# Router of a mixture of experts: logits in four column groups, ranks, slots and dispatch tile by tile, the first gather begun with the first tile

## The chip, the cores and the metric

The kernel runs on one core of one Trainium2 chip. The metric is the device time of one execution in microseconds (us); lower is better. All data are float32. In the traces one float32 matrix product of the code appears as two TensorE instructions ("passes" below), and one transpose as one.

## The reference

256 tokens of width 1024 go through two layers: sliding-window attention and a dense SwiGLU, then a pooling mixer and a top-2-of-8 expert SwiGLU, then a last RMSNorm. The part that the change touches:

```python
def moe_swiglu(h, w_router, w_gate, w_up, w_down):
    t = h.reshape(B * S, D)
    logits = jnp.dot(t, w_router, preferred_element_type=jnp.float32)
    top_val, top_idx = lax.top_k(logits, TOP_K)          # 2 of 8
    gates = jax.nn.softmax(top_val, axis=-1)
    combine = jnp.sum(jax.nn.one_hot(top_idx, N_EXPERTS) * gates[..., None], axis=1)
    for e in range(N_EXPERTS):
        out = out + combine[:, e:e + 1] * swiglu(t, w_gate[e], w_up[e], w_down[e])
```

## The kernel before

The five engines run hand-written instruction streams, in the order of the code, and meet at counting semaphores (`then_inc` raises one, `wait_ge` waits for a value). Tokens lie in T = 2 tiles of P = 128. Weights arrive by the transfer queue of SyncE (SP) into a ring of six buffers; in the expert stage each of the 8 experts has 12 chunks of 3.67 MB (4 of gate, 4 of up, 4 of down), and SP sends a chunk off once TensorE has done with the chunk that was in its buffer. Expert 0's first six chunks are sent earlier, the last of them behind the pooling mixer's last product.

The stretch of the change lies between the pooling mixer and expert 0:

- TensorE: `map_groups(t, half)` (L1196) makes a half tile of the mixer's output. `raw_transposes(t)` (L1210) transposes the new residual of a tile, 8 blocks, once VectorE has added its halves (`add_mix`, L751). `logits(t)` (L1218) has the 128 x 128 token block stationary and streams the 8 columns of the router, 8 products. Then ranks by a triangular matrix and counts by ones (L1236 to L1242), `keep_busy` transposes that nobody reads (L1180), and `gather(0, 0)` (L1251), which picks expert 0's tokens (up to 96) with a 0/1 matrix: 8 blocks x 2 tiles. Then two register loads of flags (L1346), and expert 0's gate product (L1321).
- An expert holds 64 tokens in its base part (L1321) and up to 32 more in an overflow part (L1302), which runs or not by a flag in a register. For expert 0's first gate chunk the overflow follows the base part at once, which the code calls `apart`.
- ScalarE: per tile `norm(3, t)` (sum of squares L477, root L479) and two copies of the transposes to SBUF (`rT`, L544).
- VectorE: `add_mix`, `norm(3, t)` (reciprocal L623 and scaling to `nrm` L624), then per tile copy of the logits, maximum, indices, `pick` and `mask` (L766 to L772); then for both tiles together the slots (L776, L779) and the 0/1 matrix `disp` (L790); then the counts, order of the experts and flags (L821 to L844, `flags_ready`), and `keep_xg` (L630), which scales the gathered tokens into `xg`.

## Time and profile before

| | us |
|---|---|
| three runs, median (lowest to highest) | 1188.87 (1187.67 to 1188.97) |
| the profiled execution | 1187.06 |
| its span, first to last instruction | 1185.2 |
| TensorE busy in it | 1155.3 |
| from the end of the mixer's last product to expert 0's first product | 346.92 to 358.35 |

The span is what the trace shows; 1.86 us of the execution's time lie outside it. The page gives busy time by engine and by slice, the chain of waits gives what ended last, the timelines give single instructions, and a table of stretches gives busy time, granted clock and transfers side by side. A share that is busy almost everywhere, as TensorE's here, is an average over stages; what a stage costs is read from the chain in that stage.

### The profile page before, as it was taken

To read this page: it belongs to the slowest core of one execution; us is meant where nothing else is said; L and a number is where in the kernel's file an instruction comes from. 1 tells how busy PE (TensorE), PEld (TensorE's weight loads), DVE (VectorE), ACT (ScalarE), POOL (GpSimd) and SP (SyncE) were. 2 spreads that over 40 slices of the span, in tenths; PEclk is the share of its full clock that TensorE was granted. 3 is DMA by queue.
4 is the path that set the end of the run, shared out by engine and by line. 5 is a ranking of instruction groups with operands and counts; after the bars stand their busy time and mean duration, and the time that the engine had idled before them with its cause. 6 is when DMAs were issued, how large, how long until landed. Compare 5 with 4: busy or idle time off the path is not lost.

```text
span 1185.2 us, 15075 instructions
## 1 busy us (share of the span) xinstructions
PE 1155.3 (97%) x6514; PEld 557.3 (47%) x6515; DVE 190.6 (16%) x382; ACT 129.3 (11%) x280; POOL 15.3 (1%) x52
## 2 busy tenths in 40 slices
PE   8999999999999999999999999999999999999995
PEld 7647888874474342344333335333333533333331
DVE  2642000000042120110121011011101102110102
ACT  1352000010031110000111000011100001010002
POOL 1300000000000000000000000000000000000000
PEclk9999999999999999999999999999999999999998
DMA  8434046536655799999999999999999999999992
GB/s 303 196 123 197 2 176 251 233 140 245 247 232 235 322 402 364 417 431 429 429 431 430 392 429 429 431 431 427 426 433 431 427 430 429 433 427 427 432 430 98
DMA packets 18838, 402.93 MB, mean 340 GB/s; under 512 B 3264, under 2 KB 3264, under 8 KB 4032
## 3 DMA queue, kind: packets, MB, share of 16 engines
q1 hardware_dynamic: 18752, 401.67, 80.7%
q8 instruction: 68, 1.11, 0.4%
q14 instruction: 18, 0.15, 0.0%
HBM read 400.61 MB, written 1.05 MB: 339 GB/s over the span
## 4 chain that ended last, share of the span: by engine, by line
PE 89%; DMA 7%; DVE 2%; ACT 1%; issue 0%; SPq 0%; DVEq 0%; ACTq 0%
PE bank L1321 31%; PE bank L1413 13%; PE bank L1122 13%; PE bank L1302 8%; PE bank L1156 6%; PE bank L1434 4%; DMA ring<-moe_w_up 3%; DMA ring<-moe_w_down 3%; PE bank L1080 2%; PE bank L1024 2%; PE bank L1281 1%; PE bank L1263 1%; PE bank L1000 1%; PE bank L1251 1%; PE bank L1286 1%; PE bank L1379 1%
## 5 line engine op out<-in xcount | busy, mean ns | idle before, releaser
L1321 PE MATMUL bank<-ring,arena 128*64 128x448 f32 x2048 | 391.3, 540 | 1.5 <-DMA ring<-moe_w_up 1.2
L1321 PEld LDWEIGHTS bank<-ring,arena 128*64 128x64 f32 x2048 | 145.1, 137 | 246.6 <-issue 244.6
L1413 PE MATMUL bank<-ring,arena 128*64 128x512 f32 x896 | 199.0, 599 | 6.6 <-DMA ring<-moe_w_down 4.8
L1122 PE MATMUL bank<-ring 128*128 128x256 f32 (+1 forms) x768 | 152.8, 362 | 0.0
L1122 PEld LDWEIGHTS bank<-ring 128*128 128x128 f32 x768 | 136.0, 190 | 17.0 <-issue 0.5
L1413 PEld LDWEIGHTS bank<-ring,arena 128*64 128x64 f32 x896 | 64.2, 138 | 129.8 <-issue 120.4
L1302 PE MATMUL bank<-ring,arena 128*32 128x448 f32 x1024 | 99.7, 541 | 0.0
L1156 PE MATMUL bank<-ring,arena 128*128 128x512 f32 x176 | 75.7, 592 | 0.0
L877 DVE TENSOR_TENSOR arena<-bank,arena 128x448 f32<-128x448 f32 x32 | 20.0, 625 | 334.6 <-PE bank L1321 334.6
L1302 PEld LDWEIGHTS bank<-ring,arena 128*32 128x32 f32 x1024 | 31.5, 110 | 66.6 <-issue 66.6
L1156 PEld LDWEIGHTS bank<-ring,arena 128*128 128x128 f32 x176 | 33.4, 190 | 41.7 <-issue 41.6
L1434 PE MATMUL bank<-ring,arena 128*32 128x512 f32 x448 | 51.8, 594 | 0.0
L564 ACT ACTIVATE arena<-bank 128x448 f32<-128x448 f32 x32 | 17.4, 544 | 296.8 <-PE bank L1321 296.8
L927 DVE COPY arena<-bank 64x512 f32<-64x512 f32 x8 | 5.6, 694 | 234.2 <-PE bank L1413 234.2
L722 DVE TENSOR_TENSOR arena<-bank,arena 128x256 f32<-128x256 f32 x22 | 9.3, 425 | 139.5 <-ACT arena L536 139.5
L1434 PEld LDWEIGHTS bank<-ring,arena 128*32 128x32 f32 x448 | 14.0, 110 | 36.9 <-issue 36.9
L1024 PE MATMUL bank<-ring 128*64 128x256 f32 x256 | 28.5, 381 | 0.0
L1080 PE MATMUL bank<-ring 128*128 128x512 f32 x64 | 28.5, 595 | 0.0
L536 ACT ACTIVATE arena<-bank 128x256 f32<-128x256 f32 x22 | 8.4, 384 | 141.5 <-PE bank L1122 141.5
L599 ACT ACTIVATE arena<-bank 64x512 f32<-64x512 f32 x8 | 4.7, 592 | 174.1 <-PE bank L1413 174.1
L570 ACT ACTIVATE arena<-bank 64x448 f32<-64x448 f32 x16 | 8.7, 541 | 133.6 <-PE bank L1302 133.6
L1024 PEld LDWEIGHTS bank<-ring 128*64 128x64 f32 x256 | 18.1, 137 | 9.6 <-issue 0.8
(161 smaller groups left out, 530.3 us busy)
## 6 DMA issues: line engine op xcount, KB each, us to landing
ring<-moe_w_gate SPq DMA_DIRECT2D x32, 3584.0 KB, 22.4
ring<-moe_w_up SPq DMA_DIRECT2D x32, 3584.0 KB, 27.2
ring<-moe_w_down SPq DMA_DIRECT2D x32, 3584.0 KB, 28.0
ring<-ffn_w_gate SPq DMA_DIRECT2D x2, 3072.0 KB, 10.1
ring<-ffn_w_up SPq DMA_DIRECT2D x2, 3072.0 KB, 10.2
ring<-ffn_w_down SPq DMA_DIRECT2D x2, 3072.0 KB, 14.5
ring<-ffn_w_gate SPq DMA_DIRECT2D x2, 2560.0 KB, 13.7
ring<-ffn_w_up SPq DMA_DIRECT2D x2, 2560.0 KB, 19.3
```

What stands on the lines that cost most here:

```text
L564: nc.scalar.activation(sil[:, j % 2, :], bank[2 * (j % 2)][:, 0:FJ], ACT.Silu).then_inc(sil_ready, 1)
L877: nc.vector.tensor_tensor(hid[:, js], bank[2 * (j % 2) + 1][:, 0:FJ], sil[:, j % 2, :], ALU.mult).then_inc(hid_ready, 1)
L1000: last = mm(bank[7][:, t * KVW:t * KVW + KVW], hT[:, k, t * P:t * P + P], w[:, k, KVW:2 * KVW], start=k == 0, stop=k == KD - 1)
L1024: last = mm(bank[4 + 2 * m + i // 2][64 * b:64 * b + 64, (i % 2) * S:(i % 2) * S + S], w[:, k, c:c + HD], hT[:, k, :], start=k == 0, stop= ...
L1080: last = mm(bank[2 * t + h][:, :], oT[:, 4 * m + i, t * P:t * P + P], w[:, i, h * BANK:h * BANK + BANK], start=m == 0 and i == 0, stop=m = ...
L1122: last = mm(bank[u % 4][:, half * S + ts.start:half * S + ts.stop], w[:, k, f:f + P], hT[:, k, ts], start=k == 0, stop=k == KD - 1)
L1156: last = mm(bank[4 + 2 * t + h][:, :], aT[:, u + f, t * P:t * P + P], w[:, f, h * BANK:h * BANK + BANK], start=u + f == 0, stop=u + f == N ...
L1251: last = mm(bank[6 + k // 4][:, (k % 4) * CAP:(k % 4) * CAP + CAP], nrm[:, t, k * P:k * P + P], disp[:, t, side * CAP:side * CAP + CAP], s ...
L1302: last = mm(bank[4 + up][q:q + 32, 0:FJ], xg[:, k, side + BASE:side + CAP], w[:, k, h, :], start=k < 2, stop=k >= KD - 2)
L1321: last = mm(bank[2 * (j % 2) + up][64 * h:64 * h + 64, 0:FJ], xg[:, k, side:side + BASE], w[:, k, h, :], start=k == 0, stop=k == KD - 1)
L1413: last = mm(bank[2][64 * h:64 * h + 64, :], hg[:, i0 + i, half * BASE:half * BASE + BASE], w[:, i, h * BANK:h * BANK + BANK], start=d == 0 ...
L1434: last = mm(bank[3][q:q + 32, :], hgx[:, ii, half * EXT:half * EXT + EXT], w[:, ii % ID, h * BANK:h * BANK + BANK], start=half == 0 and ii ...
```

## The change

It makes the logits another way. The router's weights, scaled and padded to 32 columns (`wide`), are stationary, and the tokens stream through, 128 columns for each of the 8 blocks; the blocks go to the four groups of 32 columns in turn, so that four partial sums lie in four quarters of the partitions (`logit_parts`). VectorE copies them out (`fold_parts`), and one product with a 0/1 matrix `fold` adds the quarters and turns the tokens to the partitions (`logits`). VectorE takes maximum and indices straight from PSUM.

Ranks, slots and `disp` are made per tile. The slot keeps its offset of 1000, and `iota_f` holds 1000 and up to match it. The gather of expert 0 starts with tile 0's part (`first_gather`), and tile 1's part follows. ScalarE, not VectorE, scales tile 1 to `nrm`. Counts and flags come behind `keep_xg`, and TensorE waits for the flags and loads one behind the first gate product, where it loaded two ahead of it. `keep_busy` transposes fall from 14 to 3. GpSimd prepares `wide`, `cols8` and `fold` at the start of the program.

```diff
+        wide = part(arena, 7680, KD, 32)
+        cols8 = part(arena, 7936, NE)
+        fold = part(arena, 7944, NE)
+        lT = part(arena, 5632, T, P)
...
-            own.link(nc.gpsimd.tensor_copy(iota_f[:, :], iota_w[:, 0:CAP]))
+            own.step(nc.gpsimd.tensor_copy(cols8, iota_w[:, 0:NE]))
+            own.link(nc.gpsimd.iota(iota_i[:, 0:CAP], pattern=[[1, CAP]], base=1000, channel_multiplier=0))
+            own.link(nc.gpsimd.tensor_copy(iota_f[:, :], iota_i[:, 0:CAP]))
+            nc.gpsimd.memset(wide[:, :, :], 0.0).then_inc(wide_clear, 1)
+            own.link(nc.gpsimd.tensor_tensor(fold, ident[:, 0:NE], ident[:, 32:32 + NE], ALU.add))
+            for g in (64, 96):
+                own.link(nc.gpsimd.tensor_tensor(fold, fold, ident[:, g:g + NE], ALU.add))
...
+            norm(3, 0)
             for t in range(T):
-                norm(3, t)
...
                     act.wait_ge(tr_done, 4 * T + 2 * t + kh + 1)
                     nc.scalar.activation(rT[:, 4 * kh:4 * kh + 4, t * P:t * P + P],
                                          bank[2 * t + kh][:, :].rearrange("p (k s) -> p k s", k=4),
                                          ACT.Copy).then_inc(rT_ready, 1)
+            norm(3, 1)
+            act.wait_ge(nrm1_ready, 1)
+            nc.scalar.activation(nrm[:, 1, :], xres[:, 1, :], ACT.Copy,
+                                 scale=rstd[:, 1:2]).then_inc(nrm_ready, 1)
             preload(ACT.Exp)
             act.wait_ge(gap_ready, 1)
...
-            gained(router[:, :, :], router[:, :, :], 3 * KD, KD).then_inc(router_ready, 1)
+            dve.wait_ge(wide_clear, 1)
+            gained(wide[:, :, 0:NE], router[:, :, :], 3 * KD, KD).then_inc(router_ready, 1)
...
             norm(3, 0)
             add_mix(1, 1)
-            norm(3, 1)
...
-            cols8 = iota_f[:, 0:NE].rearrange("p (t e) -> p t e", t=1).broadcast_to([P, T, NE])
-            for t in range(T):
+            eight = cols8.rearrange("p (t e) -> p t e", t=1).broadcast_to([P, T, NE])
...
+            def fold_parts(t):
+                dve.wait_ge(parts_done, t + 1)
+                nc.vector.tensor_copy(lT[:, t, :], bank[4 + t][:, 0:P]).then_inc(lT_ready, 1)
...
+            def choose(t):
...
-                own.link(nc.vector.tensor_copy(lg[:, t, :], bank[4 + t][:, 0:NE]))
-                own.link(nc.vector.max(top[:, t, :], lg[:, t, :]))
-                own.link(nc.vector.max_index(topi[:, t, :], top[:, t, :], lg[:, t, :]))
+                lg = bank[4 + t][:, P:P + NE]
+                own.link(nc.vector.max(top[:, t, :], lg))
+                own.link(nc.vector.max_index(topi[:, t, :], top[:, t, :], lg))
...
-                    pick[:, t, :, :], cols8,
+                    pick[:, t, :, :], eight,
                     topi[:, t, 0:2].rearrange("p (j o) -> p j o", o=1).broadcast_to([P, T, NE]), ALU.is_equal))
                 nc.vector.tensor_tensor(mask[:, t, :], pick[:, t, 0, :], pick[:, t, 1, :],
                                         ALU.add).then_inc(mask_ready, 1)
-            dve.wait_ge(mask_ready, 2)
-            dve.wait_ge(rank_done, 1)
-            own.link(nc.vector.scalar_tensor_tensor(
-                out=slot[:, :, 0:NE], in0=bank[0][:, 0:T * NE].rearrange("p (t e) -> p t e", t=T),
-                scalar=1000.0, in1=mask[:, :, :], op0=ALU.add, op1=ALU.mult))
-            own.link(nc.vector.tensor_scalar(slot[:, :, 0:NE], slot[:, :, 0:NE], -1000.0, None, ALU.add))
...
+            def place(t):
+                dve.wait_ge(mask_ready, t + 1)
+                dve.wait_ge(rank_done, t + 1)
+                own.link(nc.vector.scalar_tensor_tensor(
+                    out=slot[:, t, 0:NE], in0=bank[t][:, 0:NE], scalar=1000.0, in1=mask[:, t, :],
+                    op0=ALU.add, op1=ALU.mult))
...
+            def first_dispatch(t):
+                nc.vector.tensor_scalar(disp[:, t, 0:CAP], iota_f[:, 0:CAP], slot[:, t, 0:1], None,
+                                        ALU.is_equal).then_inc((disp_part, disp_ready)[t], 1)
...
+            fold_parts(0)
+            choose(0)
+            fold_parts(1)
+            place(0)
+            first_dispatch(0)
+            dve.wait_ge(std_ready, 3 * T + 2)
+            nc.vector.reciprocal(rstd[:, 1:2], std[:, 1:2]).then_inc(nrm1_ready, 1)
+            choose(1)
+            place(1)
+            first_dispatch(1)
+            dve.wait_ge(nrm1_ready, 1)
...
-            dispatch(0, 0)
...
             own.link(nc.vector.tensor_tensor(gate2[:, :, 0], top[:, :, 1], top[:, :, 0], ALU.subtract))
             nc.vector.tensor_tensor(gate2[:, :, 0], gate2[:, :, 0], rstd[:, :], ALU.mult).then_inc(gap_ready, 1)
-            dve.wait_ge(rank_done, 2)
-            own.link(nc.vector.tensor_copy(cnt[:, :], bank[1][:, 0:NE]))
...
-            own.link(nc.vector.scalar_tensor_tensor(out=key[:, :], in0=iota_f[:, 0:NE], scalar=-1.0 / 16,
+            keep_xg(0, 0)
+            dve.wait_ge(rank_done, 3)
+            own.link(nc.vector.tensor_copy(cnt[:, :], bank[2][:, 0:NE]))
...
+            own.link(nc.vector.scalar_tensor_tensor(out=key[:, :], in0=cols8, scalar=-1.0 / 16,
...
             nc.vector.tensor_copy(flags[:, :], flagf[:, :]).then_inc(flags_ready, 1)
-            keep_xg(0, 0)
...
-            def raw_transposes(t):
...
-            def logits(t):
+            def raw_transposes(t, kh):
...
+                if kh == 0:
+                    pe.wait_ge(xh_ready, t + 1)
+                else:
+                    pe.wait_ge(x_ready, 2 * T + t + 1)
+                for k in range(4):
+                    c = (4 * kh + k) * P
+                    last = nc.tensor.transpose(bank[2 * t + kh][:, k * P:k * P + P],
+                                               xres[:, t, c:c + P], ident[:, :])
+                last.then_inc(tr_done, 1)
...
+            def logit_parts(t):
...
                 for k in range(KD):
                     if k % 4 == 0:
                         pe.wait_ge(rT_ready, 2 * t + k // 4 + 1)
-                    last = mm(bank[4 + t][:, 0:NE], rT[:, k, t * P:t * P + P], router[:, k, :],
-                              start=k == 0, stop=k == KD - 1)
-                last.then_inc(logits_done, 1)
+                    q = 32 * (k % 4)
+                    last = mm(bank[4 + t][q:q + 32, 0:P], wide[:, k, :], rT[:, k, t * P:t * P + P],
+                              start=k < 4, stop=k >= 4)
+                last.then_inc(parts_done, 1)
...
+            def logits(t):
+                pe.wait_ge(lT_ready, t + 1)
+                mm(bank[4 + t][:, P:P + NE], lT[:, t, :], fold, start=True, stop=True).then_inc(logits_done, 1)
...
+            def first_gather(t, ks):
+                for k in ks:
+                    last = mm(bank[6 + k // 4][:, (k % 4) * CAP:(k % 4) * CAP + CAP],
+                              nrm[:, t, k * P:k * P + P], disp[:, t, 0:CAP],
+                              start=t == 0 and k % 4 == 0, stop=t == 1 and k % 4 == 3)
+                    if t == 1 and k % 4 == 3:
+                        last.then_inc(gather_done, 1)
...
             map_groups(0, 0)
             map_groups(0, 1)
             map_groups(1, 0)
             pe.wait_ge(poolT_ready, 2 * T)
-            raw_transposes(0)
+            raw_transposes(0, 0)
+            raw_transposes(0, 1)
             map_groups(1, 1)
+            raw_transposes(1, 0)
             pe.wait_ge(router_ready, 1)
             pe.wait_ge(const_ready, 1)
+            logit_parts(0)
+            raw_transposes(1, 1)
...
-            raw_transposes(1)
-            keep_busy(4)
-            logits(1)
+            logit_parts(1)
             pe.wait_ge(tri_ready, 1)
             pe.wait_ge(mask_ready, 1)
-            mm(bank[0][:, 0:NE], upper[:, :], mask[:, 0, :], start=True, stop=True)
-            mm(bank[0][:, NE:2 * NE], ones[:, :], mask[:, 0, :], start=True, stop=False)
-            keep_busy(6)
+            mm(bank[0][:, 0:NE], upper[:, :], mask[:, 0, :], start=True, stop=True).then_inc(rank_done, 1)
+            logits(1)
+            keep_busy(3)
+            pe.wait_ge(nrm_ready, 3 * T + 1)
+            pe.wait_ge(disp_part, 1)
+            first_gather(0, range(6))
             pe.wait_ge(mask_ready, 2)
-            mm(bank[0][:, NE:2 * NE], upper[:, :], mask[:, 1, :], start=False, stop=True).then_inc(rank_done, 1)
...
-            mm(bank[1][:, 0:NE], ones[:, :], mask[:, 1, :], start=False, stop=True).then_inc(rank_done, 1)
-            keep_busy(4)
+            mm(bank[1][:, 0:NE], upper[:, :], mask[:, 1, :], start=False, stop=True).then_inc(rank_done, 1)
+            mm(bank[2][:, 0:NE], ones[:, :], mask[:, 0, :], start=True, stop=False)
+            mm(bank[2][:, 0:NE], ones[:, :], mask[:, 1, :], start=False, stop=True).then_inc(rank_done, 1)
+            first_gather(0, range(6, KD))
+            pe.wait_ge(nrm_ready, 3 * T + 2)
+            pe.wait_ge(disp_ready, 1)
+            first_gather(1, range(KD))
...
+                    if apart and not up:
+                        pe.wait_ge(flags_ready, 1)
+                        ext = flag(it + 1)
                     if apart:
...
                 if apart:
-                    return
+                    return ext
...
+                return ext
...
-                gate_up(it, 0, ext, looped)
+                ext = gate_up(it, 0, ext, looped)
...
...
-            gather(0, 0)
-            pe.wait_ge(flags_ready, 1)
             pe.wait_ge(zeros_ready, 1)
-            ext = flag(0)
+            ext = None
             for it in range(NE):
-                extp, ext = ext, flag(it + 1)
-                expert(it, extp, ext)
+                extp, ext = ext, flag(it + 1) if it else None
+                ext = expert(it, extp, ext)
```

Order of TensorE before, from the first tile's logits to the gather of expert 0 (one row is one kind of product with its count in the code):

```order
L1218 MATMUL bank<-router,arena 128x8 x8
L1210 MATMUL bank<-ident,xres 128x128 x8
L1180 MATMUL bank<-ident 128x128 x4
L1218 MATMUL bank<-router,arena 128x8 x8
L1236 MATMUL bank<-mask,arena 128x8
L1237 MATMUL bank<-mask,arena 128x8
L1180 MATMUL bank<-ident 128x128 x6
L1240 MATMUL bank<-mask,arena 128x8
L1241 MATMUL bank<-mask,arena 128x8
L1242 MATMUL bank<-mask,arena 128x8
L1180 MATMUL bank<-ident 128x128 x4
L1251 MATMUL bank<-disp,nrm 128x96 x16
```

and now, from the first tile's second half of the token transposes (which follow its first half and the mixer's last product) on:

```order
L1245 MATMUL bank<-ident,xres 128x128 x4
L1256 MATMUL bank<-arena 32x128 x8
L1245 MATMUL bank<-ident,xres 128x128 x4
L1262 MATMUL bank<-arena 128x8
L1256 MATMUL bank<-arena 32x128 x8
L1288 MATMUL bank<-mask,arena 128x8
L1262 MATMUL bank<-arena 128x8
L1216 MATMUL bank<-ident 128x128 x3
L1266 MATMUL bank<-disp,nrm 128x96 x6
L1295 MATMUL bank<-mask,arena 128x8
L1296 MATMUL bank<-mask,arena 128x8
L1297 MATMUL bank<-mask,arena 128x8
```

The products with 8 streamed columns have become products of 32 x 128, one product with `fold` stands behind each set, and six of the gather's sixteen products stand ahead of the second tile's ranks.

Order of VectorE before, from the second tile's logits on:

```order
L766 COPY lg<-bank 128x8
L767 MAX top<-lg 128x8
L768 MAX_INDEX topi<-top,lg 128x8
L769 TENSOR_TENSOR pick<-iota_f,topi 128x16
L772 TENSOR_TENSOR mask<-pick 128x8
L776 SCALAR_TENSOR_TENSOR slot<-bank,mask 128x2x8
L779 TENSOR_SCALAR slot<-slot 128x2x8
L790 TENSOR_SCALAR disp<-iota_f,slot 128x96 x2
L818 TENSOR_TENSOR gate<-top 128x2
L819 TENSOR_TENSOR gate<-gate,rstd 128x2
```

and now, from the copy of the second tile's partial sums on:

```order
L783 COPY arena<-bank 128x128
L799 SCALAR_TENSOR_TENSOR slot<-bank,mask 128x8
L804 TENSOR_SCALAR disp<-iota_f,slot 128x96
L813 RECIPROCAL rstd<-std 128x1
L788 MAX top<-bank 128x8
L789 MAX_INDEX topi<-top,bank 128x8
L790 TENSOR_TENSOR pick<-arena,topi 128x16
L793 TENSOR_TENSOR mask<-pick 128x8
L799 SCALAR_TENSOR_TENSOR slot<-bank,mask 128x8
L804 TENSOR_SCALAR disp<-iota_f,slot 128x96
```

The first tile's slots and `disp` have moved ahead of the second tile's choice, and the scaling of tile 1 (L624) is gone from VectorE; its reciprocal (L813) stands between the two.

Order of TensorE before, from the end of the gather to expert 0's overflow:

```order
L1251 MATMUL bank<-disp,nrm 128x96 x16
L1346 TENSOR_LOAD flags
L1346 ISA x2
L1346 TENSOR_LOAD flags
L1346 ISA x2
L1321 MATMUL bank<-ring,arena 64x448 x16
L1325 COMPARE_AND_BRANCH
L1302 MATMUL bank<-ring,arena 32x448 x16
```

and now:

```order
L1266 MATMUL bank<-disp,nrm 128x96 x10
L1380 MATMUL bank<-ring,arena 64x448 x16
L1409 TENSOR_LOAD flags
L1409 ISA x2
L1387 COMPARE_AND_BRANCH
L1361 MATMUL bank<-ring,arena 32x448 x16
```

One register load is left, and it has moved behind the gate's sixteen products.

## Rows read from the trace of the kernel before

**Rows 1.** The page: TensorE busy; transfers busy, tenths in 40 slices.

```profile
PE 1155.3 (97%) x6514; PEld 557.3 (47%) x6515; DVE 190.6 (16%) x382; ACT 129.3 (11%) x280; POOL 15.3 (1%) x52
...
DMA  8434046536655799999999999999999999999992
```

**Rows 2.** Chain that ended last, 344 to 360 us: start, us, what.

```profile
345.19 1.73 PE bank L1196 x8
346.92 1.68 PE bank L1218 x16
348.61 0.93 PE bank L1210 x8
...
349.97 1.77 PE bank L1218 x16
...
352.89 0.39 PE bank L1240 x2
...
354.30 3.81 PE bank L1251 x32
...
358.35 1.69 PE bank L1321 x7
```

**Rows 3.** Timeline of VectorE: start, us, instruction, [idle before <-releaser].

```profile
346.96 0.69 DVE L751 TENSOR_TENSOR xres<-bank,xres 128x512 f32<-128x512 f32 x1 [1.05 <-PE bank L1196]
...
350.06 0.16 DVE L766 COPY lg<-bank 128x8 f32<-128x8 f32 x1
...
350.94 0.17 DVE L772 TENSOR_TENSOR mask<-pick 128x8 f32<-128x8 f32 x1
...
353.80 0.45 DVE L790 TENSOR_SCALAR disp<-iota_f,slot 128x96 f32<-128x96 f32 x2
...
354.44 0.16 DVE L821 COPY cnt<-bank 128x8 f32<-128x8 f32 x1
...
356.50 0.19 DVE L844 CAST flags<-flagf 128x52 int32<-128x52 f32 x1
```

**Rows 4.** Timeline of ScalarE, same stretch.

```profile
347.69 1.06 ACT L477 ACTIVATE nrm<-xres 128x1024 f32<-128x1024 f32 x1 [1.81 <-DVE xres L751]
...
348.87 0.29 ACT L479 ACTIVATE std<-ssq,eps_t 128x1 f32<-128x1 f32 x1
349.13 1.08 ACT L544 ACTIVATE arena<-bank 128x512 f32<-128x512 f32 x2
```

**Rows 5.** TensorE's register loads, 356 to 358.7: ns min/median/max, first and last start.

```profile
L1346 PEldq TENSOR_LOAD <-flags x2: 309/402/496, 356.7 to 357.6; - x2
```

**Rows 6.** The chain over the whole span, two later forms of TensorE.

```profile
364.58 3.14 PE bank L1302 x32
...
437.29 1.02 PE bank L1390 x14
```

**Rows 7.** The same chain, 842 us to the end.

```profile
850.66 6.16 PE bank L1413 x28
...
933.70 39.94 DMA ring<-moe_w_up
...
1124.94 38.26 DMA ring<-moe_w_down
...
1163.24 7.95 PE bank L1413 x28
```

**Rows 8.** Stretches: length, busy of PE, PEld, DVE, ACT, POOL, then PEclk, DMA share, GB/s.

```profile
350.00:352.00 2.00, 2.00 (x20) 2.00 (x20) 1.17 (x9) 1.70 (x3) 0.00 (x0) 1.00 0.94 401
...
385.00:390.00 5.00, 5.00 (x36) 1.71 (x36) 0.62 (x1) 0.00 (x0) 0.00 (x0) 1.00 0.44 189
480.00:500.00 20.00, 20.00 (x102) 7.48 (x100) 2.16 (x4) 1.09 (x2) 0.00 (x0) 1.00 0.99 426
1163.00:1166.00 3.00, 2.76 (x8) 0.83 (x10) 0.00 (x0) 0.00 (x0) 0.00 (x0) 0.65 0.04 18
```

**Rows 9.** Waits of the transfer queue (SP), 344 to 480 us, in all.

```profile
SPq L375 <- PE bank L1302: 64.5, 6, 20.5
```

16 lines of the change are left out of this document (5 added, 11 removed).

## The prediction

> **What bounds the kernel now.** I read the page first. TensorE is busy 97% of the span, and the transfers are full from about the fifteenth of forty slices on [rows 1]. Two engines that are both full ask where the end is set. The chain of waits says: it runs over TensorE from the mixer through the experts, and over transfers only late, at 933.70 and 1124.94 us, each 38 to 40 us from issue to landing [rows 7]. Transfers fill up because SP sends a chunk off only when TensorE has emptied a buffer: in the first stretch of experts it waited 64.5 us for the overflow product alone [rows 9], and between 385 and 390 us the transfer engines were busy for only 0.44 of the time [rows 8]. Everything that TensorE does from expert 0 on, and every transfer that is asked for by it, therefore moves with the start of expert 0's first gate product. I expect one microsecond gained there to be one microsecond at the end.
>
> That start is the number to predict. The chain [rows 2] shows the stretch: the mixer's last product ends at 346.92, tile 0's logits take 1.68 us, tile 1's transposes 0.93, tile 1's logits 1.77 from 349.97, the second rank starts at 352.89, the gather at 354.30, and the gate product at 358.35. That is 11.43 us, in which TensorE is hardly idle by the table but does small work in the order in which VectorE lets it.
>
> The last 0.24 us of it have a cause that the chain does not name. The gather ends at 354.30 + 3.81 = 358.11. The flags are written until 356.50 + 0.19 = 356.69 [rows 3], and TensorE's two register loads start at 356.7 and 357.6, a pace of 0.9 us [rows 5]. 356.7 + 2 x 0.83 is 358.35: the gate product waited for the flags and their loads, and the gather was hidden but for 0.24 us. A faster gather alone would have won nothing but that. The change also takes this wait away, so both ends move.
>
> **The change, step by step.** The prices of small products: a pass that loads 128 columns of weights and streams 8 takes 1.68/16 = 0.105 us, a transpose 0.93/8 = 0.116, a pass of the gather 3.81/32 = 0.119 [rows 2]. Before the mixer's last product nothing on the chain changes: GpSimd's new preparation runs at the start of the program, and its results are used some 340 us later, but for `wide`, which VectorE scales in the attention stage in place of the router.
>
> 1. Tile 1's first four transposes: 4 x 0.116, done at 347.38. ScalarE copies them (1.08/2, about 0.6 with its start [rows 4]) by 348.0, beside other work.
>
> 2. Partial sums of tile 0, 8 products, 16 passes. No row shows this form. Above, it is bounded by the 0.105 of a pass with full weights. Below, by streaming: four column groups side by side stream 448 columns at 3.14/32 = 0.098 per pass [rows 6], which for 128 columns is 0.028. The nearest small pass is the one with 64 columns, 1.02/14 = 0.073 [rows 6]. I take 0.065, a little less, since the weights are narrower. 16 x 0.065 = 1.04, done at 348.42.
>
> 3. Tile 1's other transposes: their input is there at 346.96 + 0.69 = 347.65 [rows 3], no wait; done at 348.88. ScalarE's copy: until 349.5. Tile 1's partial sums need it for their second half only: 8 x 0.065, and 0.18 for the last to come out (a lone pair of passes takes 0.39 [rows 2], two paces are 0.21), done at 350.2.
>
> 4. Meanwhile VectorE copies tile 0's sums. 8 columns cost 0.16 us and 512 columns 0.69 [rows 3]; on the line between them 128 columns are 0.29, bounds 0.16 and 0.69. Ready at 348.75, so the product with `fold` stands right behind the transposes and is out at 349.15 (two passes of 0.105, partly over it). Choosing took 350.06 to 351.11 with the copy [rows 3]; without the copy and its hand-over, 0.20, it is 0.85: mask of tile 0 at 350.0.
>
> 5. The rank product stands behind tile 1's partial sums and is out at 350.45. VectorE copies tile 1's sums from 350.25 to 350.55, makes the slots (0.2; the subtraction of 1000 is gone) and `disp` (0.45 for two, 0.27 for one [rows 3]): 351.05. The three `keep_busy` transposes lie in this gap and cost nothing.
>
> 6. From 351.1 TensorE has work without a gap, if its inputs come: 32 gather passes x 0.119 = 3.81, and 8 rank and count passes x 0.105 = 0.84. Done at 355.75. What must come: the mask of tile 1, wanted at 351.1 + 12 x 0.119 = 352.55. It is behind a new wait: VectorE stands still for ScalarE's root of tile 1, with `choose(1)` queued behind it. ScalarE starts at 349.5 and takes 349.16 - 347.69 = 1.47 [rows 4], so 351.0, when VectorE has just finished `disp`; reciprocal 0.2, choice 0.85: 352.1, in time by 0.4. Then ranks (first two products, 0.42 + 0.15), slots and `disp` 0.5: 353.6, wanted at 353.87. ScalarE's scaling of tile 1, bounded by its 1.06 us for a pass over 1024 columns [rows 4]: 352.3, wanted at 353.87.
>
> 7. The gate product starts at 355.8. Its first tokens are scaled by 355.7 at the latest (half the gather at 355.0, and 0.69 as the bound of a larger tile). Flags: `keep_xg` until 356.5, then the chain that took 354.44 to 356.69, 2.25 us [rows 3]: 358.75, one load 0.9: 359.65. TensorE wants the flag at 355.8 + (364.58 - 358.35) = 362.0 [rows 2, 6]. Covered by 2.3 us; without that cover it would cost 0.9 per load.
>
> Sum: 358.35 - 355.8 = 2.55, say **2.6 us**. With passes of 0.028, step 3 is held by the copies of ScalarE, and the start moves to 355.05: gain 3.3. With 0.105 it moves to 356.7: gain 1.65. The copy of step 4 at 0.69 would take 0.4 more. Against the profiled execution, 1187.06, that makes 1184.5; against the median of the runs, 1188.87, **1186.3**, a change of -0.22%. I take a difference of 0.2%, 2.4 us, as about what a measurement of this kernel can tell from no change, so the forecast lies just beyond that line.
>
> **The rivals.**
>
> *Tiling switches cost.* In the chain the overflow product, 32 columns wide, starts at 364.58, where the 64-column product that started at 358.35 ends, 6.23 us later, with nothing between [rows 2, 6]. Four switches of width come in (into and out of both sets of partial sums). If each made TensorE run dry, it would cost about the 0.18 that the last pass takes to come out, mostly seen on the three switches next to a chain step, so 0.6 in all: gain 2.0, 1186.9. The Trainium skill (TensorEngine Tiling (Array Packing), Key Properties) says that changing the tiling mode drains TensorE. By that rule the sum is 2.0, by the row 2.6; the row leaves little room for it. 5%.
>
> *The clock falls.* TensorE ran at full clock through this stretch [rows 8]. The change puts short waits into it and takes 11 of 14 fillers out. After the wait for the last chunk, the granted clock was 0.65 of full speed (the lower level of 1.2 GHz for part of the time) [rows 8], and 28 passes took 7.95 us instead of 6.16 [rows 7]: 1.8 us. Once here: gain 0.8, 1188.1. Against it: the new gaps are 0.2 to 0.6 us, while that one lay behind the wait for a whole late transfer. 9%.
>
> *It falls and stays low, the slower side.* The same at the gap ahead of the gather, but with the clock back only within the gate product. At half clock the 4.65 us of step 6 double, and each microsecond of gate work costs another. Past 5.0 us of full-speed work done at the lower level, the kernel is slower by over 0.2%; with half the gate (3.1 us) it is 2.6 - 7.8 = -5.2, so 1194. For it: small products with gaps for 4 us. Against: the one fall above cost 1.8. 5%.
>
> *The flag comes late.* If the sequencer reaches the load only when the gate's passes run out, the load of 0.9 is exposed ahead of the overflow: gain 1.7, 1187.2. Rows 5 show that it did so once, where the flags were late. 5%.
>
> *The transfers absorb it.* If the full transfer stretch did not begin with TensorE's start, the end would stay: 1188.9. For it: 0.99 busy from 480 us on [rows 8] and the late pieces of the chain [rows 7]; against: 0.44 at 385 us and SP's wait. 2%.
>
> **How the numbers follow.** The forecast has 74%, of which 48 lie at a gain above 2.4 and 26 below, since 2.6 is near the line and the passes' price decides. The rivals have 9, 5, 5, 5 and 2. Faster 0.48; same 0.26 + 0.09 + 0.05 + 0.05 + 0.02 = 0.47; slower 0.05. The range runs from the best price of a pass with about 0.8 us for the spread of the runs (1188.87 - 3.3 - 0.8) to the case where nothing is gained: 1184.8 to 1188.9.
>
> **What would show it.** In the profile after: a pass of the partial sums at 0.065 us start to start; tile 0's `disp` at about 351; tile 1's root before it; the gather's first product at 351.1 and its last at 355.7; the gate product 8.9 us behind the mixer's last product; the register load starting ahead of 360 and the overflow right at the gate's end; the two late transfer pieces in the chain shifted as a whole; granted clock 1.00 throughout. Wrong it would be if passes of 32 columns take over 0.105, if TensorE waits for the second mask or for `disp` of tile 1, or if the clock is below 1.00 between 349 and 362.

## The result, and the profile after

The changed kernel takes 1181.99 us in the median of six runs (1181.22 to 1184.53), the kernel before, on the same chip in the same session, 1188.27 (1186.63 to 1189.83). The ratio is 0.9952 with a 95% interval of 0.9938 to 0.9966: 0.48% less, 5.7 to 6.3 us. That is more than twice the gain that was forecast, and below the low end of the range, 1184.8.

The profiled execution took 1181.78. The head of its page beside [rows 1] shows nothing of this: TensorE is as full as before.

```profile
span 1179.9 us, 15066 instructions
...
PE 1151.1 (98%) x6507; PEld 552.2 (47%) x6508; DVE 190.0 (16%) x381; ACT 130.4 (11%) x281; POOL 16.6 (1%) x58
```

The chain of waits from the mixer's last product to expert 0's gate product (start, us, what; against [rows 2]):

```profile
345.73 0.44 PE bank L1245 x4
346.17 0.57 PE bank L1256 x16
346.74 0.59 PE bank L1245 x4
347.33 0.30 PE bank L1262 x2
...
348.34 0.18 DVE mask L793
...
348.65 0.36 PE bank L1288 x2
...
349.24 0.38 PE bank L1216 x3
349.62 0.12 issue
349.74 1.55 PE bank L1266 x12
...
352.11 2.31 PE bank L1266 x20
354.41 5.78 PE bank L1380 x29
```

The mixer's last product ends at 345.73, the gate product starts at 354.41: 8.68 us, where it was 11.43. By the timeline of single instructions the gate product starts at 354.34, a little over the end of the gather, which makes 8.62; in the kernel before it starts at 358.35 in both views. From here on a stretch is counted to the start by the timeline, so that the change saves 2.8 us there. The two forms of the new logits are `L1256` (sixteen passes in 0.57 us) and `L1262` (the product with `fold`). The chain leaves TensorE once, for tile 0's choice, and is back on it from 348.65 on with one gap of 0.12.

VectorE in the same stretch (start, us, instruction, idle before; against [rows 3]), and below it ScalarE (against [rows 4]):

```profile
346.88 0.29 DVE L783 COPY arena<-bank 128x128 f32<-128x128 f32 x1 [0.42 <-PE bank L1256]
...
348.51 0.29 DVE L783 COPY arena<-bank 128x128 f32<-128x128 f32 x1
349.12 0.17 DVE L799 SCALAR_TENSOR_TENSOR slot<-bank,mask 128x8 f32<-128x8 f32 x1 [0.32 <-PE bank L1288]
349.32 0.27 DVE L804 TENSOR_SCALAR disp<-iota_f,slot 128x96 f32<-128x96 f32 x1
349.51 0.16 DVE L813 RECIPROCAL rstd<-std 128x1 f32<-128x1 f32 x1
...
356.99 0.19 DVE L881 CAST flags<-flagf 128x52 int32<-128x52 f32 x1
```

```profile
349.03 0.29 ACT L491 ACTIVATE std<-ssq,eps_t 128x1 f32<-128x1 f32 x1
349.70 1.15 ACT L561 ACTIVATE nrm<-xres,rstd 128x1024 f32<-128x1024 f32 x1 [0.38 <-DVE rstd L813]
```

Read the order. `disp` of tile 0 is written at 349.32 + 0.27, the gather begins at 349.74; tile 1's root (349.03 + 0.29) is there before VectorE asks for it at 349.51, so the new wait holds nobody up. The flags are ready at 356.99 + 0.19 = 357.18, well inside the gate product. The one register load left, and the chain from it to the overflow product:

```profile
L1409 PEldq TENSOR_LOAD <-flags x1: 482/482/482, 357.2 to 357.2; - x1
```

```profile
354.94 5.64 PE bank L1380 x30
360.58 3.14 PE bank L1361 x32
```

The overflow starts at 360.58, right where the gate product ends. Nothing waited for the flag.

The late transfers in the chain, against [rows 7]:

```profile
929.71 40.40 DMA ring<-moe_w_up
...
1121.39 37.44 DMA ring<-moe_w_down
1158.88 6.25 PE bank L1476 x28
```

Each is in its old place in the chain, 4.0 and 3.6 us earlier. From expert 0's gate product to the last landing it is 1158.83 - 354.34 = 804.49 us, before 804.85; in sixteen of the eighteen profiles of this study it lies between 804.0 and 805.3, and in the other two, d2 and d3 below, where the clock is low in the gate product itself, it is 807.0 and 807.1. So **a microsecond at the gate's start is one at the end**, as the argument needed.

The two spans, 1185.2 and 1179.9, differ by 5.3 us, and these split by place: 2.8 in the router stretch, 1.2 ahead of it, 0.4 in the experts, 0.9 behind the last landing. The 1.2 has a row in each trace (granted clock, third number from the end; the first line is the kernel before, the second the changed one):

```profile
8.00:12.00 4.00, 1.73 (x9) 1.68 (x9) 2.64 (x5) 1.25 (x3) 0.00 (x0) 0.78 0.81 340
12.00:14.00 2.00, 2.00 (x8) 1.68 (x7) 0.86 (x2) 0.00 (x0) 0.00 (x0) 0.60 0.50 102
```

```profile
8.00:12.00 4.00, 1.98 (x15) 1.51 (x14) 2.68 (x6) 1.22 (x3) 0.66 (x4) 1.00 0.77 326
12.00:14.00 2.00, 2.00 (x11) 1.77 (x10) 0.63 (x2) 0.00 (x0) 0.00 (x0) 1.00 0.47 102
```

At 8 to 14 us of the execution before, TensorE ran for part of the time at the lower level, 1.2 GHz; in the execution after it did not. TensorE's work there is the same in both kernels, and of all eighteen profiles three show this fall: the first one, d1, and e3, which is built from the changed kernel. So it is the luck of two executions, and the first hint of what was missed.

### The profile page after: what moved, and what is told of

Read it like the earlier page. It is cut to its first block, busy times and chain, and to the rows that moved or that the text cites. A ratio compares the mean times of both kernels' runs of the same rounds, so it can differ in the third digit from the quotient of the medians.

```text
span 1179.9 us, 15066 instructions
## 1 busy us (share of the span) xinstructions
PE 1151.1 (98%) x6507; PEld 552.2 (47%) x6508; DVE 190.0 (16%) x381; ACT 130.4 (11%) x281; POOL 16.6 (1%) x58
## 4 chain that ended last, share of the span: by engine, by line
PE 89%; DMA 7%; DVE 2%; ACT 1%; issue 1%; SPq 0%; DVEq 0%; ACTq 0%
PE bank L1380 31%; PE bank L1476 13%; PE bank L1158 13%; PE bank L1361 8%; PE bank L1192 6%; PE bank L1497 4%; DMA ring<-moe_w_up 3%; DMA ring<-moe_w_down 3%; PE bank L1116 2%; PE bank L1060 2%; PE bank L1340 1%; PE bank L1322 1%; PE bank L1345 1%; PE bank L1442 1%; PE bank L1036 1%
## 5 line engine op out<-in xcount | busy, mean ns | idle before, releaser
L851 DVE TENSOR_TENSOR xres<-bank,xres 128x512 f32<-128x512 f32 x32 | 21.3, 685 | 8.3 <-PE bank L1340 4.7
## 6 DMA issues: line engine op xcount, KB each, us to landing
ring<-moe_w_gate SPq DMA_DIRECT2D x32, 3584.0 KB, 22.5
```

Source lines behind the costliest of these rows:

```text
L851: nc.vector.tensor_tensor(xres[:, t, hs], bank[banks + h][:, :], xres[:, t, hs], ALU.add).then_inc(xadd_done, 1)
```

## The experiments

All comparisons are made with runs of the kernel before on the same chip in the same session: its median was 1187.53 us beside the runs named c, 1187.42 beside d, 1186.64 beside e, 1187.80 beside f. The sessions ran on different chips. A second number is used besides the time: the **mean granted clock** of each execution, which comes with every timed run and not with the profiled one alone. It has three digits; 0.001 less of it stands for 1.2 us' worth of work at full speed. Below, an execution counts as one of low clock when it is at 0.993 or less; of the kernel before that holds for 20 of 28 beside c, 26 of 33 beside d, 10 of 19 beside e and 21 of 29 beside f.

**c1: is it luck?** The changed kernel again, nothing edited.

> The changed kernel once more. The two profiled executions differ by 5.3 us in their spans, of which the traces give 2.75 us to the router stretch (11.43 to 8.68 us from the mixer's last product to the first gate product) and 1.19 us to the start, where the granted clock was 0.55 to 0.60 from 10 to 14 us before and 1.00 after; the rest lies in the last transfers and the last products. Theory A (luck of the clock): the change itself is worth 2.75 us, and where the clock falls at the start and at the end differs from execution to execution; then a new set of runs comes nearer to 2.8 us (ratio 0.9976) than to 5.7. Theory B (the change has a second effect): the new set gives again 5 to 6 us (ratio about 0.995), and the start is again at full clock from 10 to 14 us.

Measured: 1181.31 us, ratio 0.9952 (0.9936 to 0.9968), gate product at 354.16. The size stands; it was not the chance of six runs.

**c2: the preparation on GpSimd alone**, in the kernel before:

```diff
+            own.step(nc.gpsimd.tensor_copy(cols8_x, iota_w[:, 0:NE]))
+            own.link(nc.gpsimd.iota(iota_i[:, 0:CAP], pattern=[[1, CAP]], base=0, channel_multiplier=0))
...
+            own.step(nc.gpsimd.memset(wide_x[:, :, :], 0.0))
+            own.link(nc.gpsimd.tensor_tensor(fold_x, ident[:, 0:NE], ident[:, 32:32 + NE], ALU.add))
...
```

> The kernel before, with GpSimd's new preparation at the start of the program (results unused, GpSimd busy until about 8.8 us instead of 7.2). Theory A: no change, within 0.1%. Theory B in the form that the busier GpSimd changes the start: 1.2 us faster (ratio 0.9990), with the granted clock at 1.00 from 10 to 14 us.

Measured: 1188.08, ratio 1.0004 (0.9991 to 1.0018). It brings nothing.

**c3 and c4: hold the clock up at the start**, in the kernel before and in the changed one, by fourteen transposes that nobody reads:

```diff
-            transposes(0, 0)
+            transposes(0, 0, (0,))
+            for _ in range(14):
+                nc.tensor.transpose(bank[7][:, 0:P], ident[:, :], ident[:, :])
+            transposes(0, 0, (1,))
```

> The kernel before, with 14 transposes that nobody reads between the two tiles' first transposes, where TensorE stood idle for 2.27 us (8.05 to 10.32 us). If the clock fell there because of that idle time, it stays at 1.00 from 10 to 14 us and the kernel gains the 1.2 us of products at half clock in every execution in which it fell: 0.6 to 1.2 us in the mean (ratio 0.9990 to 0.9995). If the fall has nothing to do with it: nothing.

> The changed kernel with the same 14 transposes. Theory A: it gains as much in the mean as the kernel before does from them, 0.6 to 1.2 us against the changed kernel. Theory B (the changed kernel has no fall at the start anyway): nothing against the changed kernel.

Measured: c3 1186.00, 0.9986 (0.9972 to 1.0), perhaps a microsecond; c4 1181.90, nothing against c1's 1181.31. The start isn't where the rest of the gain is. But the profile of c3 shows what is. Its chain, where [rows 2] has 3.81 us for the gather:

```profile
352.90 7.07 PE bank L1254 x32
359.97 6.16 PE bank L1324 x31
```

The same 32 passes took 7.07 us. The kernel before, profiled once more (f4, below), does the same. Chain and stretches (length, busy of PE, PEld, DVE, ACT, POOL, then granted clock, share of transfers, GB/s):

```profile
345.36 1.68 PE bank L1218 x16
...
353.84 5.36 PE bank L1251 x32
359.20 6.16 PE bank L1321 x32
```

```profile
349.00:351.00 2.00, 2.00 (x19) 2.00 (x19) 1.17 (x8) 1.16 (x2) 0.00 (x0) 0.92 1.03 444
351.00:353.00 2.00, 2.00 (x12) 2.00 (x11) 1.01 (x7) 0.00 (x0) 0.00 (x0) 0.50 1.06 459
...
355.00:357.00 2.00, 2.00 (x12) 2.00 (x11) 0.40 (x3) 0.04 (x1) 0.00 (x0) 0.50 0.05 18
```

**From 351 to 357 TensorE is granted 0.50 of full speed, the level of 1.2 GHz, and the stretch takes 13.77 us instead of 11.43** (its gate product starts at 359.13 by the timeline). [rows 8] show 1.00 at 350 to 352: the one execution that I had was one of those in which this doesn't happen. The changed kernel's profile has full clock too:

```profile
351.00:353.00 2.00, 2.00 (x20) 2.00 (x20) 0.68 (x4) 1.79 (x4) 0.00 (x0) 1.00 1.06 459
```

How often it happens, the mean clocks of all runs tell in part. In 77 of 109 executions of the kernel before it is 0.993 or less, median time 1188.28; in the other 32 it is higher, median 1185.76. Of 14 executions of the changed kernel one is at 0.993 or less. A mean clock doesn't say where the clock was low, so this count is a stand-in. The eighteen profiles say how good a one: all seven at 0.992 or less have a fall in the router stretch or in the gate product behind it, d1's at 0.993 has none there (its fall is at the start), and of the ten above 0.993 two (d4 and f1, at 0.994) have a shorter one. At 0.992 or less lie 60 of the 109 and none of the 14, so the fall comes in some 55 to 71 of a hundred executions of the kernel before.

**d1: the old logits with wider streams.** The 8 columns of the router are read sixteen times over, so that each pass streams 128 columns; order and waits stay.

```diff
+                    wide_r = router[:, k, :].rearrange("p (o e) -> p o e", o=1).broadcast_to([P, P // NE, NE])
-                    last = mm(bank[4 + t][:, 0:NE], rT[:, k, t * P:t * P + P], router[:, k, :],
+                    last = mm(bank[4 + t][:, 0:P], rT[:, k, t * P:t * P + P], wide_r,
```

> The kernel before, but each logits product streams the router's 8 columns 16 times over (128 columns, same result in the first 8), so that the array is fed 16 times as many columns. Theory C, formed from the first runs: in more than half of its executions the kernel before loses TensorE's full clock in the router stretch, as one profile shows (gather 7.07 us instead of 3.81, granted clock 0.50 from 353 to 359 us), because its small products leave the array nearly unfed; the changed kernel does not. The mean clock of the executions times the span gives the time at low clock: 3.6 to 12 us before, 4.7 to 7.1 us after. Then this kernel, with 32 passes of 0.128 instead of 0.105 us (0.7 us more work), is not slower but 1 to 2.5 us faster in the median (1185 to 1186.5 where before is 1187.5), and hardly an execution has a mean clock under 0.992. Rival D: the clock falls in the router stretch for another reason, or not at all; then it is 0.7 us slower and the mean clocks stay as before (0.989 to 0.997).

Measured: a mean clock of 0.993 or less in 3 of 11 executions, beside 26 of 33; time 1186.58, ratio 0.9992 (0.998 to 1.0004). Its profile has the stretch at 11.61, 0.18 longer than at full clock before. The three are at 0.993, and the one of them that was profiled has full clock in the router stretch; at 0.992 or less lies none of the 11, beside 17 of 33. Taken by the first count, (0.79 - 0.27) x 2.5 us less 0.18 would be 1.1 us; the medians show 0.84, with an interval that reaches to no gain. So what the passes of 8 columns do to the clock is part of the cause, by the clocks clearly, by the time not.

**d2: the changed kernel with the old logits.** The four column groups, `fold` and `lT` go out, everything else stays:

```diff
-                    last = mm(bank[4 + t][q:q + 32, 0:P], wide[:, k, :], rT[:, k, t * P:t * P + P],
-                              start=k < 4, stop=k >= 4)
+                    last = mm(bank[4 + t][:, P:P + NE], rT[:, k, t * P:t * P + P], router[:, k, :],
+                              start=k == 0, stop=k == KD - 1)
...
-            logits(0)
...
-            logits(1)
```

> The changed kernel with the logits made as before (tokens stationary, 8 columns streamed, no copy and no fold), all else as changed. By the rows: 16 passes of 0.105 us per tile; second tile's logits out about 0.9 us later, the gather starts at about 350.9 instead of 349.74, so 1.2 us slower than the changed kernel at full clock. Theory C with the streamed columns as the cause: besides that, low clock again in part of the executions, so the median is 2 to 4 us above the changed kernel. Theory C with the length of the stretch as the cause: 1.2 us only, mean clocks of 0.993 and more.

Measured: 1188.60, ratio 1.0012 (1.0003 to 1.0021), slower than the kernel before; the clock is low in 11 of 11. Its chain:

```profile
346.01 1.69 PE bank L1253 x16
...
348.18 1.75 PE bank L1253 x16
...
350.88 2.85 PE bank L1263 x12
...
355.29 4.41 PE bank L1263 x20
```

Sixteen passes of logits take 1.69 and 1.75 where after had 0.57, and the twelve and twenty passes of the gather 2.85 and 4.41 where they took 1.55 and 2.31. The stretch is 14.06, 5.4 more than in after; 4.2 of that lie between the gather's first pass and the gate product (8.82 against 4.67), where the work is the same and only the clock differs. By the ratios the edit costs 0.60%, 7 us, the largest effect in the study. Expected were 2 to 4 us: the start of the gather came as expected (350.88), and what the low clock takes was put too small.

**d3: the flags and two register loads ahead of the gate**, `keep_xg` behind the flags, as before:

```diff
-                        pe.wait_ge(flags_ready, 1)
-                        ext = flag(it + 1)
...
+            pe.wait_ge(flags_ready, 1)
             pe.wait_ge(zeros_ready, 1)
-            ext = None
+            ext = flag(0)
...
-            keep_xg(0, 0)
             dve.wait_ge(rank_done, 3)
...
             nc.vector.tensor_copy(flags[:, :], flagf[:, :]).then_inc(flags_ready, 1)
+            keep_xg(0, 0)
```

> The changed kernel with the flags as before: VectorE makes them ahead of scaling the gathered tokens, TensorE waits for them and loads two ahead of the first gate product. From the trace: last ranks 352.1, gates until 352.5, 2.25 us of flags: 354.8, two loads 1.65: the gate product starts at 356.4 instead of 354.34, 2.1 us slower. Rival: the wait is covered by the gather, 0 to 0.3 us slower.

Measured: 1186.17, ratio 0.9987 (0.9977 to 0.9998), low clock in 6 of 11, so 4.2 us of the gain are gone. The gate product starts at 356.09, 10.61 us behind the mixer: 2.0 of it, as expected. The rest is behind the wait:

```profile
354.44 0.94 DVE arena L646 x2
355.38 0.72 issue
356.09 7.93 PE bank L1380 x32
```

```profile
357.00:359.00 2.00, 2.00 (x10) 0.86 (x8) 0.34 (x4) 0.00 (x0) 0.00 (x0) 0.55 0.00 0
359.00:361.00 2.00, 2.00 (x9) 0.85 (x8) 0.73 (x2) 0.00 (x0) 0.00 (x0) 0.60 0.03 8
```

The gate's 32 passes took 7.93 us, 1.8 more than the 6.16 of after: a wait of 1.9 us ahead of it cost nearly as much again in clock.

**d4: the gather only when both tiles are dispatched**:

```diff
-            pe.wait_ge(disp_part, 1)
-            first_gather(0, range(6))
             pe.wait_ge(mask_ready, 2)
...
-            first_gather(0, range(6, KD))
             pe.wait_ge(nrm_ready, 3 * T + 2)
+            pe.wait_ge(disp_part, 1)
             pe.wait_ge(disp_ready, 1)
+            first_gather(0, range(KD))
             first_gather(1, range(KD))
```

> The changed kernel with the whole gather behind both tiles' dispatch. Ranks of tile 1 start at its mask, 350.43, dispatch ready at 351.5, then 32 passes of 0.119 us until 355.3: 1.0 us slower than the changed kernel by the rows. TensorE then has a pause of about 1 us ahead of the ranks; if that lets the clock fall in some executions, up to 3 us more in those.

Measured: 1185.36, ratio 0.9987 (0.9974 to 1.0001), low clock in 8 of 11. The gather stands in one piece in the chain:

```profile
351.50 5.41 PE bank L1266 x32
356.91 6.16 PE bank L1378 x32
```

At the 3.81 us of [rows 2] the gather would end at 355.31, 1.6 earlier, and the stretch, 11.43 by the timeline, would be 9.8, 1.2 more than c1's 8.62. Again the wait costs once as time, 1.2, and once more as clock, 1.6.

**e1 and f3: the column groups alone, in the kernel before.** e1 takes over `wide`, `fold`, the two forms of product and the copies, in the old order of halves, tiles, gather and flags. f3 adds fillers:

```diff
             fold_logits(0)
-            keep_busy(4)
+            keep_busy(9)
             logits(1)
+            keep_busy(3)
             fold_logits(1)
+            keep_busy(6)
```

> The kernel before with the first part of the change alone: logits by four column groups and the fold; ranks, slots, dispatch, gather, flags and all fillers as before (VectorE's two copies stand around its scaling of tile 1). By the rows the stretch changes by -0.3 to +0.2 us, since VectorE's choice of tile 0 still starts at 350.1 and the flags still hold the gate product. Theory C (16 narrow passes, which take 1.7 to 1.9 us each time and feed 8 columns, let the clock fall; in the changed kernel with old logits it fell in 11 of 11 executions): the time lost to low clock comes down from 9.5 us in the median to 6 or 7, and the kernel is 1.5 to 2.5 us faster. Rival E (it is the pauses and the order that matter): as before, within 0.5 us.

> The kernel before with the column groups alone, as in the earlier run in which its gate product came at 359.93 with the clock down from 351 to 358, and now unread transposes in the pauses that its trace shows (5 more ahead of tile 1's partial sums, 3 ahead of its fold product, 6 ahead of tile 0's ranks, 14 more in all, each 0.11 us, all in pauses of 0.4 to 0.7 us). Theory C widened (what lets the clock fall is little fed to the array over the stretch, by pauses as by narrow products): fewer than half of the executions lose more than 8 us to low clock, where it was 11 of 12, and the median is 1 to 2 us below the 1188.0 of that run. Rival: pauses do not matter, the same as that run.

Measured: e1 1187.96, ratio 1.001 (0.9998 to 1.0021), low clock in 11 of 12; f3 1186.09, 0.9992 (0.9979 to 1.0005), 4 of 12. e1's stretches:

```profile
349.00:351.00 2.00, 0.92 (x11) 0.59 (x12) 1.36 (x9) 1.40 (x2) 0.00 (x0) 0.97 1.03 444
351.00:353.00 2.00, 2.00 (x11) 2.00 (x12) 0.58 (x4) 0.00 (x0) 0.00 (x0) 0.50 1.03 444
```

TensorE is busy for only 0.92 us between 349 and 351, and from there on has 0.50. So the expectation that went by the narrow streams alone (1.5 to 2.5 us faster) failed: with them gone and pauses in their place the clock still falls. The fillers of f3 cost at most 0.1 us of waiting and take most of the low clocks away. But even with full clock f3's stretch is 11.67: the new logits are quicker on TensorE, and in the old order ScalarE comes to the transposes of tile 1 only after its sum of squares, so that TensorE waits for the copies:

```profile
345.85 1.16 ACT nrm L487 x2
...
347.32 0.98 ACT arena L554 x2
...
348.35 0.43 PE bank L1237 x8
```

**The column groups alone gain nothing.** In the changed kernel, where tile 1's copies stand ahead of its norm and TensorE has work in the gaps, they are worth the 7 us of d2; the place of the copies was not tried by itself.

**f1: the changed kernel without its three fillers.** Of all edits this is the smallest:

```diff
             logits(1)
-            keep_busy(3)
             pe.wait_ge(nrm_ready, 3 * T + 1)
```

> The changed kernel without its three unread transposes in the router stretch. They stand in a pause of VectorE's (349.24 to 349.62 in the chain after) and hide behind it, so at full clock nothing changes: 1181.3 to 1182. If the changed kernel is near the line at which the clock falls, the fall comes back in part of the executions (time lost to low clock above 8 us in some, median 1 to 3 us higher). If it is well clear of it, nothing.

Measured: 1186.21 (1180.13 to 1189.88), ratio 0.9988 (0.9973 to 1.0004); low clock in 10 of 12. Three transposes of 0.11 us, in a gap where TensorE has nothing to do, are worth 0.36% or 4.3 us. The two kernels ran in different sessions, but the kernel before had low clock equally often beside both (20 of 28 and 21 of 29). In the profile the gate product starts 10.25 us behind the mixer, 1.6 later than c1's, in the second fastest of the twelve executions:

```profile
347.00:349.00 2.00, 1.39 (x11) 1.36 (x12) 1.42 (x9) 1.59 (x4) 0.00 (x0) 1.00 0.90 387
...
351.00:353.00 2.00, 2.00 (x12) 2.00 (x10) 0.02 (x1) 1.69 (x3) 0.00 (x0) 0.50 1.06 459
```

The prediction had put them at "cost nothing", which is true and half of what there is to say: taken out, they cost most of the gain.

**f2: the flag's load behind the gate, in the kernel before.** The same edit of `gate_up` and `flag` as in the change, the rest old.

> The kernel before with one part of the change alone: the flags are waited for and loaded behind the first gate product. By the rows of before the gate product was held 0.24 us behind the end of the gather by the two register loads, so the stretch is 11.2 instead of 11.43 us (where the clock holds) and nothing else moves: 0.2 us, not to be told from no change in the median. If the trace shows a gap at the overflow, it is the load, 0.9 us.

Measured: 1186.99, ratio 0.9998 (0.9984 to 1.0013). In the profile the gather runs into the gate product without a gap (353.67 + 5.48 = 359.15). But f4, which has the two loads ahead of the gate, shows none either (353.84 + 5.36 = 359.20): at low clock the gather ends later than the loads do. So the forecast's 0.24 us is not shown by this run, and at low clock there is nothing to gain.

**f4: the kernel before, profiled again**, nothing edited; its rows stand above, behind c3.

> The kernel before once more, for a second profile of it. By the mean clocks of 80 executions, some 56 of them lost more than 8 us to low clock; theory C expects 7 in 10 that this profile shows the clock at 0.50 over about 6 us from 352 us on, and the router stretch at 14.3 instead of 11.43 us.

**e2: fillers at the end of the changed kernel**, 14 transposes ahead of each of the last two chunks of the down projection, 12 ahead of the last scatter.

> The changed kernel with unread transposes at the end: 14 (1.5 us) ahead of each of the last two waits for a chunk, where TensorE stands for about 2.3 us, and 12 (1.3 us) behind the last product, where it waits 1.8 us and more for copies and a register load. In the profiles the clock falls there in most executions: 28 passes 7.95 instead of 6.25 us, or the last products 3.32 instead of 1.99. If the fillers keep it up: 1 to 1.7 us faster than the changed kernel, 1179.5 to 1180.5 in the median. If they come in the way of a chunk that has landed: up to 1.5 us slower.

Measured: 1182.43, ratio 0.9967 (0.9953 to 0.998); the clock is higher in the mean, 0.997 beside 0.995 over the 14 of the changed kernel, and the time no better, where 1 to 1.7 us were expected: in the profile TensorE still stands for 1.23 us ahead of the last fillers.

**e3 and e4: what of the layout changes the end?** From VectorE's last instruction to the end of the span it is 3.96 us in the first profile, 3.31 in the changed kernel's. e3 puts the removed tile `lg` back into the changed kernel, unused; e4 gives the kernel before four more semaphores, unused.

> The changed kernel with the small tile lg allocated again (unused), so that all later tiles lie as before. In four profiles of kernels built on the one before, 3.96 to 4.51 us pass from VectorE's last instruction to the end of the span; in six built on the changed one 3.31 to 3.39. If the place of the tiles makes that, it is 4.0 or more here; otherwise 3.35.

> The kernel before with four more semaphores, unused, declared where the changed kernel declares its own, so that the later ones have the numbers of the changed kernel. If their numbers make the 0.7 us at the end, the time from VectorE's last instruction to the end of the span is 3.35 us; otherwise 4.0 or more.

Measured: 3.35 and 4.23, so neither moves it. Over all profiles the seven kernels without the column groups' code have 3.96 to 4.58 us there; the eleven with it, in use or left in place (d2), e1 and f3 among them, 3.31 to 3.39. c2, which only clears the tile for it on GpSimd, has 4.49. The medians are 4.23 and 3.35, so 0.9 us go with the column groups' code there, and why is open. From the last landing to the end it is 22.5 us in the median of those seven and 20.9 in that of the nine built from the changed kernel, 1.6 less, and 22.0 against 21.1 in the first two profiles, 0.9 less. What this holds besides is work of TensorE whose clock differs from one execution to the next: the 28 passes behind the last landing took 6.25 us in the changed kernel's profile and 7.95 in c1's, of the same kernel.

## Why the prediction was right, and where it was wrong

**What bounds the kernel: right.** The gate product's start moves the end one for one, by the 804 to 805 us above.

**The stretch: right in cause, and in size partly by luck.** Forecast from the mixer's end: gather at +4.18, gate at +8.88. Measured in the chain: +4.01 and +8.68. The 40 passes from the gather's first to its last were forecast at 4.65 us and took 4.67. The single terms:

- A pass of the partial sums was put at 0.065 and took 0.57/16 = 0.036. That is 0.47 us less for tile 0; 0.3 of it reached the mask, 0.2 the gather. Of the 0.57 a part is the switch of width (below): within them the sets of four passes start at 346.23, 346.34 and 346.45, which is 0.027 a pass, the lower bound of 0.028. For 0.028 the prediction had worked out a gain of 3.3 us, and it was 2.8. So a pass priced too high and 0.5 us spent elsewhere offset each other, and 2.6 came out near; up to tile 0's mask the switches are some 0.3 of it. Choosing took 0.86, forecast 0.85.
- The copy of 128 columns: 0.29 forecast between 0.16 and 0.69, 0.29 measured.
- Flags: forecast at 358.75, which is 357.6 with the earlier start taken off, measured 357.18; no wait for them. d3 shows what they cost in the old place: 2.0 us.
- The clock was at 0.993 or less in one of the changed kernel's 14 executions, at 1184.53 us, 3.2 more than the median of the others; another, at 0.994, took 1184.44. The late flag and the absorbed gain are not seen.

**The switches of width: left out of the sum.** The chain has no gap between `L1245` and `L1256`, but the starts of the single instructions show a price. The last transpose and the first set of partial sums in the changed kernel's profile:

```profile
345.89 0.27 PE L1245 MATMUL bank<-ident,xres 128*128 128x128 f32 x1
346.10 0.32 PE L1256 MATMUL bank<-arena 128*32 128x128 f32 x4
```

Transposes follow each other by 0.11 us, here it is 0.20, and the copies of tile 0 that the sums read had been done since 344.7. On the way back the last set starts at 346.45 and the next transpose at 346.67, 0.22 where a set takes 0.11, and the second transpose follows after 0.17. c1 and c4 show the same intervals to 0.01 us. So a switch costs 0.1 to 0.2 us. That is near the 0.18 of the rival to which the prediction gave 5%, and it did not show in the gain because the passes came out cheaper. The Trainium skill (TensorEngine Tiling (Array Packing), Key Properties) says that a change of the tiling mode drains TensorE. In the two rows the first pass starts 0.07 us ahead of the end that the trace gives the transpose, so the trace shows the delay and no full stop.

**The baseline: the step that failed.** "TensorE ran at full clock through this stretch [rows 8]" was true of the profiled execution and false of more than half of the executions, up to seven in ten. The prediction then looked for falls of the clock in the changed kernel only, as a price of the change, and not in the kernel before, as something that the change could take away. The sum has a term missing. Sized by the runs: a fall costs the kernel before 2.3 to 3.0 us (stretches of 13.77 to 14.38 against 11.43), or 2.5 by the medians of the two groups; by the mean clocks it happens in 0.55 to 0.71 of its executions and in 0 to 0.07 of the changed kernel's, so **1.3 to 1.9 us in the mean**, as an estimate. Nor was the range made for it: its low end took the best pass and 0.8 us of spread.

**The end of the span: not foreseen, 0.9 to 1.6 us**, of which 0.9 behind VectorE's last instruction; cause open.

The sum now: 2.8 + 1.3 to 1.9 + 0.9 to 1.6 is 5.0 to 6.3, against 5.9 between the medians over all runs (109 of the kernel before at 1187.42, 14 of the changed one at 1181.55) and 5.6 between their means. The fastest execution of each, 1184.01 and 1180.41, differ by 3.6, near 2.8 + 0.9. The last part of the miss is the baseline itself: the three runs shown had a median of 1188.87, 1.4 us above that of the 109, and the forecast of the time was counted from it.

**What stays open** is why one execution of the kernel before falls and the next doesn't. f4 and the first profile have the same instructions in the same order, and TensorE is busy for 2.00 of 2.00 us in each of f4's stretches until the clock goes. Pauses alone don't decide: those of the changed kernel (busy for 1.74 of 2.00 us from 347 to 349 and 1.88 from 349 to 351) leave the clock at 1.00. Where they are longer it fell, in the profiles of e1, d3, d4 and f1. The Trainium skill (TensorE: Matmul & The Clock Gate, A second HAM failure mode: psum-queue depth-cycling) tells of a kernel whose clock swings between its levels because TensorE idles a little between groups of products, often. e1, with three pauses of 0.4 to 0.7 us and low clock in 11 of 12, goes with it, though its profile shows one fall and no swing. f4, with no pause in the table, is not of that kind; there, by d1, the width of the stream has a part in it.

## What to carry to other kernels

Before summing up what an edit saves on the critical path, look at the granted clock of every run, not only of the profiled one: where the mean differs from run to run, the stretch in which small products follow each other has two prices, and a change there moves how often each is paid. A short gap on TensorE costs itself and may cost as much again in what follows, so a filler of a few tenths of a microsecond in it can be the best instruction of the change. Taking work off one engine pays only when the order of the others lets its successor start; test an edit alone and inside the whole, as the column groups show (nothing alone, 7 us inside).

## What the runs showed of the hardware that was not expected

- Passes of 32 x 128 float32 weights in four column groups, the token block streaming, took 0.036 us each with the switch of width, 0.027 within it, against 0.105 for 128 columns of weights and 8 streamed. The switch cost 0.1 to 0.2 us (0.20 from start to start on the way in, 0.22 and 0.17 on the way back, where 0.11 is the pace).
- The clock can fall to 1.2 GHz while TensorE is busy without a pause by the table, with passes that stream 8 columns each (f4: granted 0.50 from 351 to 357, after transposes and logits back to back), and stay there for 6 to 7 us, in one execution and not in the next of the same program.
- With three transposes, 0.33 us of work, the mean clock was 0.993 or less in 1 of 14 executions, without them in 10 of 12.
- A TensorE wait of 1.9 us (d3) was followed by 1.8 us of lost speed in the gate product, where the granted clock was 0.55 and 0.60.
